# Where four blocks of a modulation product are computed: TensorE in the attention stage, or VectorE, partly between two expert phases

**Profiler page.** The page is one execution under the profiler, slowest core; times in us unless marked ns, Lnnn a source line. Parts: engine busy times, 40 slices in busy tenths (PEclk is TensorE's granted clock), DMA queues, the critical chain, the costliest instruction groups (busy, mean ns, idle before and its releaser), DMA issues.

```text
span 1374.5 us, 13838 instructions
## 1 busy us (share of the span) xinstructions
PE 1251.7 (91%) x5118; PEld 519.0 (38%) x5118; DVE 391.1 (28%) x844; ACT 210.0 (15%) x441; POOL 69.9 (5%) x86
## 2 busy tenths in 40 slices
PE   6999989888999998898988899899999999888896
PEld 3445544544433333232332266453333333322232
DVE  4387655526211111111211034451121112111112
ACT  2312115611111111010101011111111011010010
POOL 0123000000000000000000000000000000000000
PEclk9999989999999999999999999999999999999999
DMA  9958678464799999999999993539999999999994
GB/s 356 372 226 338 234 273 304 185 247 190 285 421 422 422 423 422 421 422 422 422 422 422 418 381 159 208 123 391 421 422 422 422 422 422 422 422 422 422 422 189
DMA packets 83265, 486.55 MB, mean 354 GB/s; under 512 B 6176, under 2 KB 7712, under 8 KB 34080
## 3 DMA queue, kind: packets, MB, share of 16 engines
q1 hardware_dynamic: 81216, 481.91, 85.9%
q10 hardware_dynamic: 2016, 4.21, 0.9%
HBM read 485.04 MB, written 1.05 MB: 354 GB/s over the span
## 4 chain that ended last, share of the span: by engine, by line
PE 59%; SPq 19%; DMA 12%; DVE 6%; issue 2%; ACT 2%; POOL 0%; POOLq 0%; ACTq 0%; DVEq 0%
PE PS L740 19%; SPq L289 14%; DMA ring<-in_moe_w_up 10%; PE PS L759 10%; PE PS L578 8%; PE PS L767 5%; SPq L294 4%; PE PS L548 2%; PE PS L851 2%; PE PS L869 2%; PE PS L641 2%; PE PS L732 2%; DMA ring<-in_attn_w_in 2%; PE PS L460 1%; PE PS L605 1%
## 5 line engine op out<-in xcount | busy, mean ns | idle before, releaser
L740 PE MATMUL PS<-ring,KQH 128*64 128x512 f32 x2048 | 483.6, 616 | 35.0 <-DMA ring<-in_moe_w_up 33.3
L740 PEld LDWEIGHTS PS<-ring,KQH 128*64 128x64 f32 x2048 | 147.5, 141 | 316.3 <-issue 277.4
L759 PE MATMUL PS<-ring,KQH 128*64 128x512 f32 x1024 | 230.7, 592 | 0.9 <-ACT KQH L1048 0.9
L1532 DVE COPY TMP<-PS 64x512 f32<-64x512 f32 x64 | 43.7, 683 | 472.4 <-PE PS L759 472.4
L759 PEld LDWEIGHTS PS<-ring,KQH 128*64 128x64 f32 x1024 | 73.7, 137 | 146.9 <-issue 145.5
L767 PE MATMUL PS<-TMP,KQH 128*128 128x512 f32 x256 | 118.4, 605 | 1.6 <-DVE TMP L1532 1.6
L578 PE MATMUL PS<-ring,KQH 128*128 128x512 f32 x256 | 116.6, 599 | 0.0
L1035 ACT COPY TMP<-PS 64x512 f32<-64x512 f32 x64 | 37.2, 581 | 468.0 <-PE PS L759 468.0
L1547 DVE TENSOR_TENSOR KQH<-KQH,PS 128x256 f32<-128x256 f32 x64 | 38.7, 605 | 196.3 <-ACT KQH L1054 196.2
L415 POOL COPY KQH<-KQH 128x512 f32 x62 | 38.1, 614 | 864.1 <-PE PS L740 776.4
L767 PEld LDWEIGHTS PS<-TMP,KQH 128*128 128x128 f32 x256 | 46.0, 189 | 73.6 <-issue 70.3
(11 more groups left out here) (224 smaller groups left out, 796.4 us busy)
## 6 DMA issues: line engine op xcount, KB each, us to landing
ring<-in_moe_w_gate SPq DMA_DIRECT2D x128, 1024.0 KB, 26.9
ring<-in_moe_w_up SPq DMA_DIRECT2D x128, 1024.0 KB, 26.8
ring<-in_moe_w_down SPq DMA_DIRECT2D x64, 2048.0 KB, 28.8
ring<-in_ada_w SPq DMA_DIRECT2D x24, 2048.0 KB, 15.5
ring<-in_attn_w_in SPq DMA_DIRECT2D x2, 4096.0 KB, 12.8
ring<-in_attn_w_in SPq DMA_DIRECT2D x2, 2048.0 KB, 21.2
ring<-in_attn_w_out SPq DMA_DIRECT2D x1, 4096.0 KB, 15.0
ring<-in_pool_w_in SPq DMA_DIRECT2D x1, 4096.0 KB, 25.1
```

The source lines that it names most:

```text
L740: ins = mm(PS[64 * f:64 * f + 64, 4, :], xs[:, k, 0:SLOTS], gu_w[s][:, :, k, 256 * f:256 * f + 256], start=k == 0, stop=k == KC - 1)
L759: ins = mm(PS[64 * f:64 * f + 64, 6, :], lhs, dn_w[s][:, c, 512 * f:512 * f + 512], start=c == 0, stop=c == 3)
L1532: return V.tensor_copy(y_sb[64 * second:64 * second + 64, 0:512], PS[0:64, 6, :])
```

**Old kernel.**

- time, median of 3: 1376.86 us (1376.77 to 1377.25)
- the profiled execution, its time: 1376.48 us
- its span in the profile: 1374.5 us
- TensorE busy: 1251.7 us (91%)
- VectorE busy: 391.1 us (28%)
- ScalarE busy: 210.0 us (15%)
- read from HBM: 485.04 MB, 354 GB/s over the span
- chain that ended last, by engine: TensorE 59%, SyncE's queue 19%, DMA 12%, VectorE 6%, ScalarE 2%

**Task.**

```python
c_act = jax.nn.silu(c)
for i in range(2):
    mod = (c_act @ ada_w[i] + ada_b[i])[:, None, :]
    sh1, s1, g1, sh2, s2, g2 = jnp.split(mod, 6, axis=-1)
    h = modulate(rms_norm(x, norm1_g[i]), sh1, s1)
    y = diff_attention(h, ...) if i == 0 else pool_mixer(h, ...)
    x = x + g1 * y
    h2 = modulate(rms_norm(x, norm2_g[i]), sh2, s2)
    x = x + g2 * moe(h2, ..., w_gate[i], w_up[i], w_down[i])
```

**Patch.** Block 8 is summed by VectorE behind block 7, ahead of the first attention unit's maxima, and finished in unit 4. Blocks 11, 9 and 10 are loaded in six half blocks of 2.1 MB behind the first expert phase, into slot 1 of the ring, where expert 0 of layer 1 was loaded before; that expert is now loaded when all six are summed. VectorE sums the first half block between the second and the third pooling window and the other five behind the last window, and TensorE finishes block 11 ahead of the pooling output product, block 9 in its last quarter and block 10 behind it. The products of blocks 8 to 11, their copies and their reductions are gone. The column `c` is saved in `ccol_sb` for the late sums.

```diff
-PE_BLOCKS = (0, 1, 8, 9, 10, 11)
-ADA_AT = {0: 8, 2: 9, 6: 10, 8: 11}
+PE_BLOCKS = (0, 1)
+FIN_AT = {4: 8}
+LATE_BLOCKS = (11, 9, 10)
+LATE = [(i, part) for i in LATE_BLOCKS for part in range(2)]
...
 # SyncE, first stages
-            for i in range(4, 8):
+            for i in range(4, 9):
                 for part in range(2):
...
                     load_rows(i, part, 2)
-                if i == 5:
-                    sp.wait_ge(proj_done, 6)
-                    load_ada(8, 0)
-            sp.wait_ge(ada_acc, 12)
+            sp.wait_ge(ada_acc, 14)
             sp.dma_start(unit(2), rows_of(w_out[0], 0, D)).then_inc(w_in_s["o"], 16)
             sp.wait_ge(proj_done, 10)
-            load_ada(9, 1)
-            sp.wait_ge(mod_mm, 6)
-            load_ada(10, 0)
-            sp.wait_ge(mod_mm, 8)
-            load_ada(11, 1)
             L = layers[0]
-            sp.wait_ge(mod_mm, 12)
             load_expert(L, 0, 0)
...
 # SyncE, between the expert phases
                     sp.wait_ge(L.acc_done, 4)
-                    load_expert(L1, 0, L1.slot(0))
                     sp.dma_start(TMP[:, 0:1024], inv_n_d[0].partition_broadcast(P)).then_inc(invn_in, 16)
+                    for n, (i, part) in enumerate(LATE):
+                        if n >= 3:
+                            sp.wait_ge(ada_acc, 14 + n - 2)
+                        w = ada_w[1, 512 * part:512 * part + 512, D * (i - 6):D * (i - 5)]
+                        sp.dma_start(late_w[n % 3], w.rearrange("(k p) n -> p k n", p=P)).then_inc(late_in[n % 3], 16)
                     sp.wait_ge(y1_done, 8)
                     load_expert(L1, 1, L1.slot(1))
+                    sp.wait_ge(ada_acc, 14 + len(LATE))
+                    load_expert(L1, 0, L1.slot(0))
                     sp.wait_ge(po_done, 4)
+                    sp.wait_ge(mod_used, 12)
                     load_expert(L1, 2, L1.slot(2))
...
 # TensorE, attention units
-                if u in ADA_AT:
-                    ada_mm(ADA_AT[u], (0, 1, 0, 1)[ADA_AT[u] - 8])
-                if u - 1 in ADA_AT:
-                    ada_fin(ADA_AT[u - 1])
+                if u in FIN_AT:
+                    ada_fin(FIN_AT[u])
...
             def fin_start(i):
 
+                if i >= 9:
+                    pe.wait_ge(ada_acc, 16 + 2 * LATE_BLOCKS.index(i))
+                    pe.wait_ge(mod_used, 9 if i == 11 else 10)
+                    return
                 pe.wait_ge(ada_acc, 2 * (i - 1))
                 pe.wait_ge(mod_used, i)
...
             def norm_transpose(n):
 
-                stay_busy((4, 9, 4)[n], (3, 7, 7)[n])
+                if n == 2:
+                    stay_busy(2, 6)
+                    ada_fin(10)
+                else:
+                    stay_busy((4, 9)[n], (3, 7)[n])
                 pe.wait_ge(xn_ready, 2 * n + 2)
+                if n == 2:
+                    pe.wait_ge(mod_used, 12)
...
 # TensorE, pooling
             pe.wait_ge(y1_ready, 8)
+            ada_fin(11)
             pe.wait_ge(pout_in, 16)
             for q in range(4):
+                if q == 3:
+                    fin_start(9)
                 for k in range(KC):
                     ins = mm(bank(q), y1T[:, k, P * (q // 2):P * (q // 2) + P],
                              pout_w[:, k, 512 * (q % 2):512 * (q % 2) + 512], start=k == 0, stop=k == KC - 1)
+                    if q == 3:
+                        fin_product(9, k)
                 ins.then_inc(po_done, 1)
...
 # VectorE
+            def accumulate_part(i, part):
+
+                acc, n = acc_of[i], LATE.index((i, part))
+                w = late_w[n % 3]
+                dve.wait_ge(late_in[n % 3], 16 * (n // 3) + 16)
+                for k in range(4):
+                    c = ccol_sb[:, 4 * part + k:4 * part + k + 1]
+                    if part == 0 and k == 0:
+                        ins = V.tensor_scalar(acc, w[:, k, :], c, None, ALU.mult)
+                    else:
+                        ins = V.scalar_tensor_tensor(acc, w[:, k, :], c, acc, ALU.mult, ALU.add)
+                    if k < 3:
+                        link(ins)
+                ins.then_inc(ada_acc, 1)
...
-            for i in range(5, 8):
+            for i in range(5, 9):
                 accumulate(i, 2)
-                if i >= 6:
+                if 6 <= i < 8:
                     mod_use(i - 1)
...
             for g, w in enumerate(WINDOWS):
+                if g == 2:
+                    accumulate_part(*LATE[0])
                 dve.wait_ge(up_ready, 2 * g + 2)
...
+            for i, rows_half in LATE[1:]:
+                accumulate_part(i, rows_half)
+            mod_use(11)
             residual(2, 0, lambda q: dve.wait_ge(po_done, q + 1))
```

More of the change, by code:

```diff
@@ L53 @@
 OUT_SCALE = 1 - LAM_INIT
-PE_BLOCKS = (0, 1, 8, 9, 10, 11)
-ADA_AT = {0: 8, 2: 9, 6: 10, 8: 11}
-UNIT_LOADS = ((0, 2, 8, 10), (1, 3, 9, 11), ("k", 4, 5, 6, 7))
+PE_BLOCKS = (0, 1)
+FIN_AT = {4: 8}
+UNIT_LOADS = ((0, 2), (1, 3), ("k", 4, 5, 6, 7, 8))
+LATE_BLOCKS = (11, 9, 10)
+LATE = [(i, part) for i in LATE_BLOCKS for part in range(2)]
 COL_PARTS = (0, 1, 3, 4)
@@ L134, in program @@
         modraw = ring[:, work:work + 1024]
-        acc_of = {3: ring[:, work + 6144:work + 7168], 5: ring[:, work + 3072:work + 4096], 7: ring[:, work + 5120:work + 6144]}
+        acc_of = {3: ring[:, work + 6144:work + 7168], 8: ring[:, work + 6144:work + 7168], 5: ring[:, work + 3072:work + 4096], 7: ring[:, work + 5120:work + 6144]}
         raw = ring[:, work + 1024:work + 2048]
@@ L196, in t2 @@
             return ap.rearrange("p (t e) -> p t e", t=NT)
+        acc_of |= {i: slot[0][:, 8192 + 1024 * (i - 9):9216 + 1024 * (i - 9)] for i in (9, 10, 11)}
+        late_w = [slot[1][:, 4096 * b:4096 * b + 4096].rearrange("p (k n) -> p k n", k=4) for b in range(3)]
         pool_w = slot[2][:, 0:8192].rearrange("p (k n) -> p k n", k=KC)
@@ L212, in program @@
         ssk, msk = stat[:, 18:34], stat[:, 34:50]
+        fin_t, ccol_sb = stat[:, 50:58], stat[:, 58:66]
         neglam = stat[:, 76:77]
@@ L228, in col, with fin_bank @@
             return cols[:, c:c + 8]
+        def fin_bank(i):
+            return {9: 7, 10: 4, 11: 5}.get(i, 0)
         def bias_col(i):
@@ L237, in program @@
         rw_in, bias0_in, bias1_in = sem("rw_in"), sem("bias0_in"), sem("bias1_in")
+        late_in = [sem(f"late_in_{b}") for b in range(3)]
         unit_in = [[sem(f"unit_in_{u}_{half}") for half in range(2)] for u in range(3)]
@@ L302, in load_columns @@
                              rows_of(ada_w[i // 6], D * (i % 6) + 512 * half, 512)).then_inc(unit_in[u][half], 16)
-            def load_ada(i, u):
-                for half in range(2):
-                    load_columns(i, half, u)
             def load_rows(i, part, u):
@@ L335, in _ @@
                     load_rows(i, part, 2)
-                if i == 5:
-                    sp.wait_ge(proj_done, 6)
-                    load_ada(8, 0)
-            sp.wait_ge(ada_acc, 12)
+            sp.wait_ge(ada_acc, 14)
             sp.dma_start(unit(2), rows_of(w_out[0], 0, D)).then_inc(w_in_s["o"], 16)
             sp.wait_ge(proj_done, 10)
-            load_ada(9, 1)
-            sp.wait_ge(mod_mm, 6)
-            load_ada(10, 0)
-            sp.wait_ge(mod_mm, 8)
-            load_ada(11, 1)
             L = layers[0]
-            sp.wait_ge(mod_mm, 12)
             load_expert(L, 0, 0)
             sp.wait_ge(oT_ready, 4)
-            sp.wait_ge(mod_used, 12)
+            sp.wait_ge(mod_used, 9)
             load_expert(L, 2, 2)
@@ L447, in _ @@
             mm, tr = nc.tensor.matmul, nc.tensor.transpose
[L449 to L462, removed]
             def by_column(i, v, k):
@@ L470, in ada_fin, with fin_start @@
             def ada_fin(i):
[L472 to L484, removed]
+                fin_start(i)
+                for k in range(KC):
+                    fin_product(i, k)
+            def fin_start(i):
+                if i >= 9:
+                    pe.wait_ge(ada_acc, 16 + 2 * LATE_BLOCKS.index(i))
+                    pe.wait_ge(mod_used, 9 if i == 11 else 10)
                     return
-                ins.then_inc(mod_fin, 1)
-            def fin_start(i):
                 pe.wait_ge(ada_acc, 2 * (i - 1))
@@ L493, in fin_product @@
             def fin_product(i, k):
-                acc = acc_of.get(i, modraw)
+                acc, b = acc_of.get(i, modraw), fin_bank(i)
                 if i % 6 in COL_PARTS:
-                    ins = mm(PS[:, 0, k:k + 1], by_column(i, acc, k), ones[:, 0:1], start=True, stop=True)
+                    ins = mm(PS[:, b, k:k + 1], by_column(i, acc, k), ones[:, 0:1], start=True, stop=True)
                 elif k % 4 == 3:
                     half = k // 4
-                    ins = mm(bank(half), ones, acc[:, 512 * half:512 * half + 512], start=True, stop=True)
+                    ins = mm(bank(b + half), ones, acc[:, 512 * half:512 * half + 512], start=True, stop=True)
                 if k == KC - 1:
```

(41 more changed lines are left out.)

**After the run.** About level: a run takes 0.35% more time than it did.

The kernel after takes 1381.47 us (median of 6 runs, 1377.09 to 1385.04) against 1376.82 us before: a ratio of 1.0035 (95% interval 1.002 to 1.005), 4.6 us slower.

What follows compares the result with a forecast made beforehand. The prediction took the expert phases as bound by full DMA engines, so only attention and pooling change the length: about 4 us off plus 7.5 us on gives about 3.5 us more, 1380.4 us, range 1372 to 1386.

Steps and rivals of the forecast that it cites:

- The phases are bound by the weights' stream: Expert phases: DMA engines full at 421 GB/s, so kernel length changes as much as attention and pooling ahead of them.
- Block 8's sum is exposed: Ahead of attention's first maxima: eight multiply-adds on VectorE put 10.3 us on, plus 1 us for a low TensorE clock.
- The strongest way to the other side: Attention: block 8's sum mostly hidden under the last projections, giving 1371.5 us; faster by over 0.2% had chance 0.19.
- The attention units: Attention: nine units without products need 32.7 instead of 46.8 us, block 11's finish gives about 1 more: 15 us off.
- Pooling: Stretch between the expert phases: late sums, waits and finishes put 7.5 us on in all.
- the delay of the third window: Pooling: the first half block, 5.1 us on VectorE, delays the third window and the group products by some 0.5 us.
- the wait for block 11's second half: Pooling, behind the last window: TensorE waits for a 5.1 us half block, about 2 of it covered: 3 us.
- its finish: Pooling, ahead of the output product: block 11's finish is two 512-wide matmuls, 2 us.
- block 9's products inside the last quarter: Pooling, output product: block 9's small products add 1 us.
- block 10's behind it: Pooling, behind the output product: block 10's small products add another 1 us.
- The late sums fit under the output product: Pooling: the remaining four half blocks, 20.6 us on VectorE, fit under the 27.75 us output product.
- Expert 0's late load: Ahead of layer 1's expert phase: expert 0's load, though late, still lands before routing is over.

Runs made afterwards that it cites:

- first trace: The kernel after, unchanged, profiled in the longest execution of its first six runs, 1385.04 us; those runs' median was 1381.47 us.
- second trace: The kernel after, unchanged, run and traced once more in an execution of 1383.10 us; measured 1381.47 us (6 runs), ratio to before 1.0032.

**Why the prediction was right.**

**Direction and size.** Forecast was 3.5 us more, 1380.4 us; measured were 4.6 more, 1381.5 us. The structure held: a gain in attention, a larger loss between the two expert phases, and phases that pass both on unchanged. The sizes of the two parts did not: both were forecast too small, and the sum owes part of its closeness to that. The main cause of the slower kernel is that TensorE now finishes three late blocks, and waits for the first of them, on the serial path between the phases. With those waits and finishes left out, and every late load and sum kept, the kernel took 1370.7 us in place of 1381.5; with only block 11's finish and its wait kept it took 1376.8 us, the time of before (1377.0). So the late finishes cost 10.8 us, and the attention stage gained 6.2.

**The phases are bound by the weights' stream.** Right: DMA share 1.01 at 420 to 421 GB/s in both kernels, and the two phases' lengths moved by less than 2 us while the work ahead of them moved by 4 to 14.

**Block 8's sum is exposed.** The step was that nothing runs beside the eight multiply-adds that VectorE does ahead of the first maxima, priced at 11.3 us with 1 us for a low clock behind them. The exposure is right, the clock's share was not there. From the end of the last projection to the scores for unit 2 it took 9.4 us before and 19.4 in both traces of the kernel after, 9.9 more, and with block 8's load and sum left out the kernel took 1370.9 us, 10.6 less. The scores and block 7's finish at this place took 2.08 and 3.50 us before the change already, so the low clock cost nothing new there. The strongest way to the other side, a sum hidden behind the projections, did not happen: VectorE began it 0.1 us after the last projection had ended, since it first used block 6, which TensorE finishes inside that projection, and stood idle for 5.9 us ahead of that. Without this wait not much of the sum could have been hidden either. The second half of block 8's weights was issued at 185.7 us in the first trace, and no load of these blocks landed in under 7.4 us, so it was there at 193.1 us at the earliest, where VectorE began on it at 196.5. By this estimate some 3 of the 10 us could have been saved; no run tried it.

**The attention units.** The term was too small. The prediction let a unit without modulation take 3.63 us and took 15 us off. That 3.63 was the distance of two maxima just behind each other; without the modulation blocks four units took 13.60 us, 3.40 each. From the scores issued in unit 0 to those issued in unit 13 the kernel before needed 61.5 us and the kernel after 44.0 (second trace): 17.5 off. So the output product ended 7.4 us earlier in the first trace and, counted from the last projection, 7.5 in the second, and not 4. About 2 us of it went again ahead of the first expert product, to matmuls at a low clock: in the second trace the spreading products took 9.18 us in place of 7.37.

**Pooling.** This is the step that was mis-sized: 7.5 us forecast for the whole stretch, 11.1 measured in the second trace of the kernel after (14.3 in the first). Term by term, forecast and then measured there: the delay of the third window, 0.5 and 0 (the group products began 30.8 us after the transposes in both kernels); the wait for block 11's second half, 3 and 2.6; its finish, 2 and 3.4, since it ran at a low clock behind the wait; block 9's products inside the last quarter, 1 and 2.4 (1.9 of their own; the rest is the wide passes that stand between them, 0.48 us each against 0.43 in a row, at a granted clock of 1.00); block 10's behind it, 1 and 3.1 up to the routing products. The routing itself then took 0.4 us less than before. So the terms that were mis-sized are the one-column products with the low clock behind them, 2 us forecast and 5.5 measured, and block 11's finish, whose low clock the prediction put at nothing. Sixteen one-column passes took 3.58 us, 0.22 each, and the trace lists a weight load of 128x128 for every one of them. The trace of the kernel before had that price already: block 7's finish, the same sixteen passes, took 3.50 us there. Behind them the clock was low as well. Windows of TensorE alone, kernel after, first trace, and below them the kernel in which block 11's finish alone was kept, with four fillers there and no such products:

```profile
875.00:880.00 5.00, 5.00 (x19) 1.00 1.02 423
880.00:885.00 5.00, 3.49 (x17) 0.62 0.90 329
885.00:890.00 5.00, 3.82 (x25) 0.50 1.01 426
```

```profile
875.00:880.00 5.00, 3.20 (x9) 1.00 1.01 419
880.00:885.00 5.00, 3.82 (x37) 1.00 1.01 421
885.00:890.00 5.00, 5.00 (x13) 1.00 1.02 423
```

A row gives the window, its length, TensorE's busy time (and instructions), the granted clock as a share of 2.4 GHz, and DMA share and GB/s. The small products ran from 877.9 to 881.5 us. The clock read 1.00 in each microsecond up to 881 and 0.50 from 882 on; it stayed at 1.00 behind the fillers. The transposes in these windows took 3.26 us and 1.53. It is so in every trace: the five with block 10's finish at this place have 3.19 to 3.26 us there, the three without it (the kernel before among them) 1.53. The Trainium skill, TensorE: Matmul & The Clock Gate, section What's actually happening, says that the low clock is the resting state and that activity of the array lifts it. The traces agree in part: the clock read 0.50 where TensorE had stood idle for 1.5 us behind the small products, but 1.00 through an idle stretch of 1.8 us behind the four fillers. What made the difference is not settled, as products and number of fillers changed together.

**The late sums fit under the output product.** Right: the five half blocks ended, with VectorE's use of block 11 behind them, 14 us ahead of the product's end in the first trace. But they leave no room for shifting the finishes. When block 11's finish was moved one quarter later, TensorE lost its 2.7 us wait and met VectorE's queue again in the last quarter (1.4 us), and the time stayed at 1381.4 us. VectorE gets to block 11 only behind its five half blocks, at 861.7 us in that run.

**Expert 0's late load.** Right: with the load as late as in the change but the finishes gone, pooling's stretch was 114.2 us against 114.5 before.

The two errors of size had opposite signs. By the times, the gain in attention was 6.2 us and not 4, and the loss in pooling 10.8 and not 7.5; so the sum missed by only 1.1 us where its parts missed by 2 and 3. That much of the close number is luck.

**What to carry to other kernels.**

A sum on an idle engine is free only where other work covers it, as the late ones were here (with their finishes left out, the stretch took 114.2 us against 114.5 before). What then has to be priced is each point where the busy engine takes the sum back: the wait, the finishing products with their weight loads, and the clock behind both. Put such a finish where its consumer needs it and where the summing engine has long been done: here VectorE used block 11 behind a queue of five half blocks, and block 9's finish waited for that, so shifting one wait mostly moved it. The trace of the kernel before often holds the price of such a finish: a one-column one had taken 3.5 us there, not 1. And before a sum goes ahead of a loop's first instruction, look whether anything else can run meanwhile; block 8's ten microseconds were fully visible.

**What the runs showed that was not expected.**

- TensorE's granted clock read 1.00 during 3.6 us of one-column products and 0.50 behind them: it fell right at their end in the first trace of the kernel after and 1.5 us later in the second. Behind fillers of 512 columns it stayed full in the same place. The two kernels compared differ in the products and in the number of fillers (two and four), so the share of each is not settled.
- The one-column passes took the same 0.22 us at either clock: sixteen of them 3.58 us at 1.00 (block 10's finish) and 3.52 us at 0.50 (block 7's, in the same trace). Two 128x512 products of four passes in all took 1.99 us at 1.00 and 3.37 to 3.75 at 0.50.
- Fillers that end 8.6 us before the real work starts kept nothing: 0.50 when the scores came, as without them. Fillers that reach to within 0.6 us of the work kept the clock at 1.00 and were worth 1.4 us by the traces.
- Two traces of the same kernel differ by 3.2 us in one stretch of 125, for the most part by the clock. A single trace is a poor reference for an effect of that size; a forecast of 6 us less for the moved finish of block 11, built on one trace, missed: it brought nothing that the times show.
